# Third mixer: where two projections of the second half run among the score rounds and the attention

**Trace summary.** The page is one execution under the profiler, slowest core; times in us unless marked ns, Lnnn a source line. Parts: engine busy times, 40 slices in busy tenths (PEclk is TensorE's granted clock), DMA queues, the critical chain, the costliest instruction groups (busy, mean ns, idle before and its releaser), DMA issues.

```text
span 2205.7 us, 39168 instructions
## 1 busy us (share of the span) xinstructions
PE 2026.4 (92%) x17207; PEld 1287.5 (58%) x17207; DVE 606.8 (28%) x1024; ACT 491.9 (22%) x667; POOL 233.2 (11%) x95
## 2 busy tenths in 40 slices
PE   9989888877777998999989889999999999998997
PEld 8878643443343898899989873433343433343334
DVE  5662311111111862544485631010000010010002
ACT  4521221111222442433456320000000000000001
POOL 4730000000000650000165000000000000000000
PEclk9999788888888999999999999999999999999999
DMA  8221499999999531356633327999999999999992
GB/s 316 78 115 39 194 424 424 424 425 423 423 424 417 191 122 51 115 182 200 222 123 140 128 115 261 388 397 419 418 418 411 386 417 419 418 419 418 419 418 101
DMA packets 134764, 653.06 MB, mean 296 GB/s; under 512 B 9824, under 2 KB 32480, under 8 KB 89440
## 3 DMA queue, kind: packets, MB, share of 16 engines
q1 hardware_dynamic: 134624, 650.95, 74.0%
HBM read 649.86 MB, written 1.05 MB: 295 GB/s over the span
## 4 chain that ended last, share of the span: by engine, by line
PE 72%; DMA 16%; DVE 7%; ACT 3%; issue 1%; SPq 0%; DVEq 0%; ACTq 0%
PE psum L1870 17%; DMA ring<-in_w_down 15%; PE psum L1933 9%; PE psum L1876 5%; PE psum L526 5%; PE psum L525 5%; PE psum L527 5%; PE psum L689 4%; PE psum L1664 3%; PE psum L1938 3%; PE psum L1897 2%; PE psum L2189 2%; PE psum L1853 1%; PE psum L559 1%; PE psum L1621 1%
## 5 line engine op out<-in xcount | busy, mean ns | idle before, releaser
L1870 PE MATMUL psum<-ring,arena 128*32 128x384 f32 (+1 forms) x3584 | 368.0, 541 | 5.9 <-DVE arena L2115 4.3
L589 POOL TENSOR_TENSOR ring_r<-ring,ring_r 128x1024 fp32r<-128x1024 f32 x86 | 221.2, 2591 | 953.4 <-ACT ring_r L579 936.2
L527 PE MATMUL psum<-ring_r 128*128 128x256 f32 x944 | 266.0, 282 | 0.0
L1870 PEld LDWEIGHTS psum<-ring,arena 128*32 128x32 f32 x3584 | 114.7, 110 | 223.2 <-issue 212.8
L1933 PE MATMUL psum<-ring,arena 128*32 128x512 f32 x1600 | 199.7, 600 | 4.9 <-DMA ring<-in_moe_w_down 4.9
L527 PEld LDWEIGHTS psum<-ring_r 128*128 128x128 f32 x944 | 179.5, 190 | 0.0
L525 PE MATMUL psum<-ring_r 128*128 128x256 f32 x608 | 175.7, 289 | 0.5 <-POOL ring_r L589 0.4
L526 PE MATMUL psum<-ring_r 128*128 128x256 f32 x608 | 172.0, 283 | 0.0
L2078 DVE TENSOR_TENSOR arena<-arena,psum 128x512 f32<-128x512 f32 (+1 forms) x42 | 23.7, 616 | 504.0 <-PE psum L1876 357.1
L1621 PE MATMUL psum<-ring,arena 128*32 128x512 f32 x1024 | 141.7, 705 | 20.3 <-DMA ring<-in_w_up 20.3
L1643 PE MATMUL psum<-arena 64*128 64x256 f32 x272 | 98.7, 534 | 45.7 <-ACT arena L1703 45.5
(11 more groups left out here) (410 smaller groups left out, 2864.3 us busy)
## 6 DMA issues: line engine op xcount, KB each, us to landing
ring<-in_w_gate SPq DMA_DIRECT2D x64, 1024.0 KB, 16.1
ring<-in_w_down SPq DMA_DIRECT2D x32, 2048.0 KB, 21.0
ring<-in_w_up SPq DMA_DIRECT2D x64, 1024.0 KB, 20.1
ring<-in_moe_w_gate SPq DMA_DIRECT2D x64, 1024.0 KB, 22.2
ring<-in_moe_w_down SPq DMA_DIRECT2D x64, 1024.0 KB, 20.6
ring<-in_moe_w_up SPq DMA_DIRECT2D x48, 1024.0 KB, 19.5
ring<-in_moe_w_gate SPq DMA_DIRECT2D x64, 768.0 KB, 20.6
ring<-in_moe_w_up SPq DMA_DIRECT2D x48, 768.0 KB, 19.7
```

The source lines that it names most:

```text
L527: return nc.tensor.matmul(out, al, bh, start=False, stop=stop, **kw)
L589: eng.tensor_tensor(lo[:, :, c], w[:, :, c], w_hi[:, :, c].bitcast(F32), ALU.subtract)\
L1870: mm = nc.tensor.matmul(bank(b0 + j)[n * MORE:(n + 1) * MORE, 0:Q], z_Xg[:, x:x + MORE], w[:, (2 * h + j) * Q:(2 * h + j + 1) * Q], start= ...
```

**Old kernel.**

| | us |
|---|---|
| median of 3 runs | 2205.18 (2203.47 to 2213.76) |
| the profiled execution: its own time | 2207.54 |
| the profiled execution: its span | 2205.7 |
| TensorE busy in the span | 2026.4 |
| VectorE, ScalarE, GpSimd busy | 606.8, 491.9, 233.2 |
| one ScalarE copy of a projected half out of a bank (L2443, at 1225.10) | 0.60 |
| one ScalarE table load | 1.28 |
| silu of the second half's gate (L3044, at 1240.78) | 1.06 |

**Task.**

```python
def hgrn2_mixer(h, lb, w_in, norm_g, w_out):
    b, t, d = h.shape
    q, f, i, g = jnp.split(h @ w_in, 4, axis=-1)
    ...
    log_f = jnp.logaddexp(jnp.log(lb), jnp.log1p(-lb) + jax.nn.log_sigmoid(f))
    k = (1.0 - lb) * jax.nn.sigmoid(-f)
    qh = jax.nn.silu(heads(q)) * (HGRN_DK ** -0.5)
    o = gated_chunkwise(qh, k, heads(i), log_f)
    o = rms_norm_2(o, norm_g) * jax.nn.silu(heads(g))
    return o.reshape(b, t, d).astype(h.dtype) @ w_out
```

**Patch.** The value projection hi1 is no longer a step of its own; it becomes the fill of the first half's attention, in two parts of two quarters. The gate projection hg1 is issued behind rounds 1 and 2 of the second half, two quarters each, and the blocks of the output projection fill the rounds from 3 on. ScalarE copies one half of hg1 behind its part of round 1, the other behind round 2, and the silu of the gate with its two table loads moves from round 2 to round 4.

```diff
         class ProjectionFill:
-            def __init__(self, proj, name):
-                self.proj, self.name, self.done = proj, name, 0
+            def __init__(self, proj, name, parts=((0,), (1,), (2,), (3,))):
+                self.proj, self.name, self.parts, self.done = proj, name, parts, 0
 
             def fill(self, n):
                 for _ in range(n):
-                    if self.done < 4:
-                        self.proj(self.name, (self.done,))
+                    if self.done < len(self.parts):
+                        self.proj(self.name, self.parts[self.done])
                         self.done += 1
...
-            proj("hi1")
-            attend_tensor(pe, HG[0], ProjectionFill(proj, "hg1"))
+            attend_tensor(pe, HG[0], ProjectionFill(proj, "hi1", ((0, 1), (2, 3))))
...
                 gated_tensor_round(pe, HG[1], n)
-                if n >= 2:
+                if n in (1, 2):
+                    proj("hg1", (2 * n - 2, 2 * n - 1))
+                elif n >= 3:
                     out.fill(1)
...
             s.name("h1v")
-            keep(1, "g", halves(HG[1].gate))
             attend_scalar(act, HG[0])
             for n in range(1, NL + 1):
                 gated_scalar_round(act, HG[1], n)
                 if n == 3:
                     gated_scalar_rows(act, HG[1])
-                if n == 2:
+                if n <= 2:
+                    keep(1, "g", halves(HG[1].gate), parts=(n - 1,))
+                if n == 4:
+                    act.wait_ge(*s.last())
                     nc.scalar.activation(HG[1].gate, HG[1].gate, ACT.Silu).then_inc(*s.step())
                     s.name("h1gate")
                     act.preload_act_table_set(EXP_LN)
```

**Effect.** Change in run time: +0.33%.

Over 20 runs of each kernel the changed kernel takes 2213.74 us (median; 2208.16 to 2221.20), the kernel before 2206.47 us (2201.11 to 2213.76). The ratio is 1.0033, with a 95% interval of 1.0021 to 1.0046: 7.3 us slower, between 4.6 and 10.1. Six of the 20 runs of the changed kernel lie at 2218 to 2221 us and the other 14 at 2208 to 2215; the profiled execution took 2215 us, and none of the six was profiled.

A forecast was written before the change was run, and what follows sets the result against it. TensorE was taken as fully busy through the first attention, then waiting for VectorE and ScalarE in the second half's rounds. Terms: -11.6 + 10.8 + 2.5 - 1.0 + 1.1 + 1.7 = +3.5 us, giving 2208.5 us, range 2202 to 2214.

The forecast's parts named there:

- Everything behind starts 11.6 us earlier: First half's attention: with the value projection in the gate projection's place, it and all behind start 11.6 us earlier.
- The way from round 1 to 2 and from 2 to 3 is serial: Second half's score rounds: scores, half projection, copy, exponential run serially, 10.5 to 10.6 us each; both 21.2 instead of 10.4.
- The dropped clock costs about 2.5 us: Second half: the dropped clock falls on round 1 and the start of the first half projection, about 2.5 us more.
- Round 3 to 4 gets 1.0 us shorter: Second half's score rounds: round 3 to 4 takes 3.5 instead of 4.5 us, since its inputs are there.
- the silu with its table loads, now ahead of the exponential of round 5, shows 1.1 us: ScalarE before round 5: silu with two table loads, 3.6 us, stands ahead of the exponential; 1.1 us shows.
- One block of the output projection moves behind the rounds, 1.7 us: Output projection: one block no longer fits into round 2 and moves behind, 1.7 us more.
- The stated danger: Second half: clock stays at half through both projection halves and the waits between, 11.5 us more, about 2220 us.

**Why the prediction was right in direction and mechanism, and half too small.**

The prediction was 2208.5 us, 3.5 us more than before; measured were 7.3 us more, with an interval (4.6 to 10.1) that does not hold the 3.5. The change stayed within 0.5%, as forecast with a chance of 0.91. That the median of 2213.74 us lies inside the range of 2202 to 2214 by 0.3 us is luck, as single runs of this kernel spread over 13 us.

**The main cause.** The change took 11.5 us of value projection from in front of the first half's attention and put 11.5 us of gate projection between score rounds 1 and 3 of the second half. ScalarE's stream has the copy of each projected half ahead of the exponential that the next round needs, so TensorE projects, then waits for copy, exponential and multiply, and its clock falls. The way from round 1 to 3 grew from 10.45 to 27.54 us, 17.1 us against the 10.9 us won in front. With only the exponentials moved ahead of the copies that way took 18.25 us, and the kernel was 0.7 us over the one before instead of 7.3, with an interval (1.5 less to 2.6 more) that holds zero. Of the 9.3 us between 27.54 and 18.25, 2.7 are a fall of the clock in the gap that the order opened; the kernel with TensorE's gaps filled by small matmuls whose results nothing uses, and the wait for the copy kept, still took 22.26 us there.

**"Everything behind starts 11.6 us earlier", as the value projection is no step of its own any more: nearly right.** Round 0 of the second half starts 11.5 us earlier, round 1 only 10.9 us earlier. The missing 0.6 us is VectorE, which is held up ahead of round 1 (last section).

**The way from round 1 to 2 and from 2 to 3 is serial (scores, half projection, copy, exponential, multiply), twice 10.5 to 10.6 us at full clock: right mechanism, slightly small.** With the clock held up by filler matmuls, the two ways measured 10.8 and 11.5 us, together 22.3 instead of 21.2. The second is longer because round 3 also waits for a bank of PSUM, the memory that TensorE writes to: VectorE has to take the scores of round 2 out of it (0.64 us, L2319) after the multiply. I had read the wait of round 4 as typical. Round 4 takes another bank, which held the transposed keys, and ScalarE had copied those out before it even began the exponential of round 4.

**"The dropped clock costs about 2.5 us": the term that was mis-sized.** I placed one fall of the clock, on round 1. There were two. After the first half of the projection TensorE idled 2.96 us, and round 2 ran at half clock again, 3.78 us, with the first part of the second half behind it. The granted clock of the changed kernel shows it:

```profile
1234.30:1238.10 3.80, 3.74 (x17) 3.77 (x18) 3.38 (x4) 0.00 (x0) 0.00 (x0) 0.50 0.02 4
1238.10:1244.80 6.70, 6.64 (x49) 6.44 (x47) 0.00 (x0) 0.02 (x1) 0.00 (x0) 0.86 0.00 0
1244.80:1247.70 2.90, 0.00 (x1) 0.00 (x1) 1.35 (x3) 1.52 (x2) 0.00 (x0) 0.85 0.00 0
1247.70:1251.50 3.80, 3.80 (x18) 3.80 (x19) 3.06 (x5) 0.00 (x0) 0.00 (x0) 0.50 0.00 0
1251.50:1258.30 6.80, 6.80 (x51) 6.80 (x51) 0.00 (x0) 0.04 (x1) 0.00 (x0) 0.84 0.00 0
```

It is 0.50 (1.2 GHz) in each round, and back at 2.4 GHz within each half of the projection. Filling the gaps took 5.3 us off: 2.6 for the first fall, close to the forecast, and 2.7 for the second, which the sum lacked. The second is not certain: with the exponential put ahead of the copy for round 3 alone, which changes nothing up to round 2, round 2 stood behind the same 2.96 us of idle time and ran at full clock, 2.05 us. One profile of the changed kernel cannot say how often it falls; the spread of its 20 runs (2208 to 2221 us) leaves room for both.

The Trainium skill, page "TensorE: Matmul & The Clock Gate", section "HAM oscillation — how this bites in real kernels", describes bursts of work with waits for DMA between them, after each of which the next burst starts at the low clock again. The trace of the changed kernel shows the same with waits for VectorE: its two rounds behind idle stretches of 5.05 and 2.96 us took 3.75 and 3.78 us, against 2.05 and 2.05 once these were filled. The 2.05 us behind an unfilled 2.96 us, just told, shows that here a wait of that length did not always bring the low clock.

**Round 3 to 4 gets 1.0 us shorter, and the silu with its table loads, now ahead of the exponential of round 5, shows 1.1 us: first right, second wrong here.** Round 3 to 4 went from 4.51 to 3.58 us. The silu showed nearly nothing: round 5 came 3.71 us after round 4, before the change 3.62. Round 3 was so late that ScalarE had caught up behind it. When round 3 came earlier (with both exponentials ahead of the copies), the price appeared: 4.74 us from round 4 to 5.

**One block of the output projection moves behind the rounds, 1.7 us: right.** From the attention of the second half to the router the kernel takes 30.27 us, before 28.33, so 1.9 us more.

In sum, the trace's 7.4 us less the forecast 3.5 are 3.9: the second fall of the clock 2.7, the longer serial way 1.1, the start 0.7, the output block 0.2, less 0.8 between round 3 and the attention (0.7 us gained where 0.1 lost was forecast). The stated danger (the clock low throughout both halves of the projection, 11.5 us more, about 2220 us) did not come in any of the four traces with the change: the clock was at 2.4 GHz again within each half, where it had fallen at all. What the six runs at 2218 to 2221 us did stays open, as none of them was profiled.

**What to carry to other kernels.**

When filler work is put between dependent steps on one engine, follow its consumer too. A copy that nothing waits for soon belongs behind the operation that the next step needs; in the same stream, its place alone was worth 6.6 us here. Compare moved work with the slack at the new place, not with the idle time of the whole: rounds 1 to 3 had 5 us free (10.45 us less 5.3 of two rounds of 1.8 and one output block of 1.7 at full clock), and got 11.5 us of work, which is why even the repaired order only came back to where it had started. And where TensorE waits 3 us between bursts, put a price on the low clock for each gap, with the chance that it does not fall, and not once in all.

**What the runs showed of the hardware that I had not expected.**

VectorE's cumulation of the decays (16 scans) takes 3.01 us in the trace of before, and 5.69 us in the changed kernel, 5.70 in the one with filled gaps. GpSimd's work for the weights of the next projection now falls on the same time. VectorE's timeline, first of the kernel before, then of the changed one:

```profile
1220.43 3.01 DVE L2746 TENSOR_TENSOR_SCAN arena<-ones,arena 128x64 f32<-128x64 f32 x16
```

```profile
1220.75 5.69 DVE L2746 TENSOR_TENSOR_SCAN arena<-ones,arena 128x64 f32<-128x64 f32 x16
1226.48 0.75 DVE L2416 SCALAR_TENSOR_TENSOR arena<-psum,small,arena 128x512 f32<-128x512 f32 x1
```

GpSimd's in the changed kernel, at the same time:

```profile
1219.08 4.67 POOL L589 TENSOR_TENSOR ring_r<-ring,ring_r 128x1024 fp32r<-128x1024 f32 x2 [2.79 <-ACT ring_r L579]
```

The second of GpSimd's two operations and the second scan, taken alone:

```profile
1221.39 2.36 POOL L589 TENSOR_TENSOR ring_r<-ring,ring_r 128x1024 fp32r<-128x1024 f32 x1
1221.50 2.39 DVE L2746 TENSOR_TENSOR_SCAN arena<-ones,arena 128x64 f32<-128x64 f32 x1
```

Before, GpSimd ended at 1214.15 and VectorE's scans began at 1220.43. Of the 2.7 us, 0.6 showed ahead of round 1. Over the whole changed kernel a scan takes 0.258 us in the median. The second one here starts 0.11 us behind GpSimd's operation, takes 2.39 us and ends 0.14 us behind it. The Trainium skill, page "SBUF — State Buffer", section "Who interferes with whom", says that a VectorE operation with both inputs in SBUF contends with a GpSimd operation that reads SBUF, and calls the contention an exclusive lock. These rows agree with it, 2.39 us beside 2.36; no run here separated the two engines, so the cause is read off the timing and not shown by an experiment.

The other surprise is the scatter where nothing changed: up to 6 us ahead of the change and 6 us behind it between single traces. The timed differences of all four kernels agree with what their traces show near the change, so the change itself does not act there. A difference of 7 us could only be read from a common starting point near the change.
